# A hybrid decoder step on one core: new orders at the end of layer b's input projection and at three places near the head of a stage

## The diff under test

Prompt tile 0 is loaded from ACT's queue, as the first thing that ACT does, and no longer from SP's. In projection a, for the first pair alone, DVE does `partial_2(0, 0)` ahead of `rotate(at + 1)` and `partial_2(0, 1)` ahead of S4. In prompt attention a, step 1 has its scores in banks 4 to 7, so that PE needs no mask for them; step 2 waits for the masks of step 0 alone, and the first turn waits for those of step 1. In projection b, the sample unit of columns 5 is the first of the ten, with the order of the functions swapped to match; ACT's copies of the sample's keys and values move from the fifth unit to the seventh, behind the chunk copy there; the key tokens go ahead of the hidden product of the values, and on ACT the key tokens' square ahead of the values' Silu.

```diff
@@ load_inputs @@
-    x_tile(0)
     sp.dma_start(B[:, 0], w[:, 0:HK, 0:WA]).then_inc(S.lasting_sem("pa_b11"), 16)
     x_tile(1)
@@ project_a_stage, scalar @@
+                act.dma_start(S.x[:, 0, :], S.dram["x_prompt"][0, 0:SEQ:TILES, :]).then_inc(S.s_x[0], 16)
                 act.wait_ge(s_gt, 1)
@@ project_a_stage, vector @@
                     rotate(at)
                     weight_sum_3(p)
                     norm(at + 2)
+                    if p == 0:
+                        partial_2(0, 0)
                     rotate(at + 1)
                     if p == 0:
+                        partial_2(0, 1)
                         dve.wait_ge(s_s2, 1)
                         nc.vector.tensor_tensor(S4, A12, S2, ALU.subtract).then_inc(s_s4, 1)
                     rotate(at + 2)
                     weight_sum_4(p)
-                    partial_2(p, 0)
-                    partial_2(p, 1)
+                    if p:
+                        partial_2(p, 0)
+                        partial_2(p, 1)
                     bottom_right(p, 0)
@@ attend_a_stage @@
-        SC = [S.wide[0], S.wide[1]]
+        def score_banks(p):
+            return [S.wide[2], S.wide[3]] if p == 1 else [S.wide[0], S.wide[1]]
@@ turn(p) @@
                     pe.wait_ge(s_e, 2 * p + 1)
+                    if p == 0:
+                        pe.wait_ge(s_m, 4)
@@ scores(p) @@
-                    if p:
+                    SC = score_banks(p)
+                    if p == 2:
+                        pe.wait_ge(s_m, 2)
+                    elif p > 2:
                         pe.wait_ge(s_m, 2 * p)
@@ project_b_stage @@
-    last_units = [unit(c, t, "plain") for c, order in ((5, range(TILES + 1)), (7, (TILES, *range(TILES)))) for t in order]
+    last_units = [unit(c, t, "plain") for c, order in ((5, (TILES, *range(TILES))), (7, (TILES, *range(TILES)))) for t in order]
@@ compress(i), tensor @@
                     if i == 8:
+                        C.tokens(pe, 0)
                         for quarter in range(4):
                             C.hidden(pe, 1, quarter)
-                        C.tokens(pe, 0)
@@ linear(u), scalar @@
-                    for f in functions if u.t % 2 == 0 else functions[::-1]:
+                    for f in functions if u.t % 2 else functions[::-1]:
@@ last_units, scalar @@
-                    if u.v == 4:
+                    i = u.v - 1
+                    if i == 1:
+                        act.wait_ge(s_rot, NQK)
+                    if 1 <= i < 8:
+                        C.copy_out(act, i - 1, 1)
+                    if i == 5:
                         act.wait_ge(s_ev, len(turned))
                         nc.scalar.activation(T.kT[:, :, :, :], KT[:, :, :, SEQ:TOK], ACT.Copy)
...
-                    i = u.v - 1
-                    if i == 1:
-                        act.wait_ge(s_rot, NQK)
-                    if 1 <= i < 8:
-                        C.copy_out(act, i - 1, 1)
...
                     if i == 8:
+                        C.act_finish(act, 0)
                         C.silu(act, 1)
-                        C.act_finish(act, 0)
```

More of the change, by code:

```diff
@@ L1140, in mask @@
                         dve.wait_ge(s_sc, 2 * p + e + 1)
-                        nc.vector.tensor_tensor_reduce(probs[i], SC[e][:, 0:W0], tables[t % 2][:, :], -SCALE, 3e38,
+                        nc.vector.tensor_tensor_reduce(probs[i], score_banks(p)[e][:, 0:W0], tables[t % 2][:, :], -SCALE, 3e38,
                                                        ALU.add, ALU.min, low[:, i:i + 1]).then_inc(s_m, 1)
```

## The program it belongs to

```
layer a:  u = rms_norm(x, g) @ w_in_a            # q, k, v for three dilated windows, and z
          q, k = rope(rms_norm(q)), rope(rms_norm(k))
          three windowed attentions, merged by their softmax denominators
          x = x + (out * silu(z)) @ w_out_a
layer b:  u = rms_norm(x, g) @ w_in_b            # q, six key/value parts, 48 gates (sigmoid), z
          compressed keys and values: chunks of 32 tokens -> silu(chunk @ w1 + pe) @ w2, keys normed
          three attentions (compressed, selected blocks, window), weighted by the gates
          x = x + (out * silu(z)) @ w_out_b
```

## Where the time went without the edit

| | us |
|---|---|
| median of 3 runs | 1164.32 |
| lowest and highest | 1163.28, 1166.26 |
| the profiled execution, its own time | 1165.58 |
| its span in the trace | 1163.8 |
| PE busy (7742 matmul instructions) | 1098.3 (94% of the span) |
| DVE, ACT, POOL busy | 612.4, 411.8, 384.9 |

### One profiled run, no edit

One profiled execution on the slowest core, in us unless ns is written; L12 is line 12 of the kernel. 1 busy time (PEld: TensorE's weight loads), 2 busy tenths in 40 slices (PEclk: granted clock), 3 DMA queues, 4 the chain that ended last, 5 costly groups with the idle time before them and its releaser, 6 DMA issues. The chain is left out here.

```text
span 1163.8 us, 21099 instructions
## 1 busy us (share of the span) xinstructions
PE 1098.3 (94%) x7742; PEld 671.6 (58%) x7742; DVE 612.4 (53%) x1349; ACT 411.8 (35%) x953; POOL 384.9 (33%) x443
## 2 busy tenths in 40 slices
PE   7899999999899999899999988999998989898898
PEld 4444444444577863455545576555557979696553
DVE  2676767423555741245556312666664455646464
ACT  4121212222566520222212342666664444434210
POOL 0465656100000000068643111545555635262000
PEclk9899999999999999999999998999999999999899
DMA  7444436657610898415688972402004967654911
GB/s 285 144 144 147 151 133 207 209 178 264 221 56 1 322 390 329 174 65 197 248 299 301 352 220 81 132 1 74 2 1 113 256 183 226 200 186 136 266 53 59
DMA packets 87640, 203.91 MB, mean 175 GB/s; under 512 B 9634, under 2 KB 37202, under 8 KB 86386
## 3 DMA queue, kind: packets, MB, share of 16 engines
q1 hardware_dynamic: 87538, 202.56, 52.9%
HBM read 189.75 MB, written 75.37 MB: 228 GB/s over the span
## 5 line engine op out<-in xcount | busy, mean ns | idle before, releaser
L516 PE MATMUL bank<-region,pa_row_sums 128*128 128x512 f32 x160 | 73.5, 614 | 3.7 <-DVE pa_partial L812 3.7
L516 PE MATMUL bank<-region,la_hT 128*128 128x512 f32 x160 | 73.0, 609 | 1.0 <-DMA region<-in_a_w_in 0.7
L1886 PE MATMUL bank<-region,lb_oT 128*128 128x512 f32 (+1 forms) x192 | 73.3, 535 | 0.4 <-DVE lb_oT L259 0.4
L751 POOL TENSOR_TENSOR pa_rstd<-pa_mean_square,consts 128x8 f32<-128x8 f32 (+1 forms) x27 | 46.8, 1734 | 72.2 <-DVE pa_mean_square L844 72.2
L2595 POOL TENSOR_TENSOR x<-cs_chunks_turned 128x496 f32<-128x496 f32 x32 | 40.0, 1251 | 92.3 <-ACT cs_chunks_turned L2682 57.6
L516 PE MATMUL bank<-x,la_hT 128*128 128x512 f32 x160 | 70.5, 593 | 0.0
L3044 POOL TENSOR_SCALAR ab_probs<-ab_probs,ab_rec,lb_gates 128x128 f32<-128x128 f32 (+3 forms) x96 | 58.3, 624 | 35.0 <-DVE ab_rec L3090 34.9
L2680 DVE COPY cs_chunks_turned<-bank 64x512 f32<-64x512 f32 x64 | 43.7, 683 | 36.4 <-PE bank L2536 36.0
L1109 POOL TENSOR_TENSOR la_z<-la_z,aa_rec 128x512 f32<-128x512 f32 x4 | 4.2, 1044 | 163.5 <-DVE aa_rec L1124 163.5
L2682 ACT ACTIVATE cs_chunks_turned<-bank 64x512 f32<-64x512 f32 x64 | 38.0, 593 | 54.5 <-PE bank L2536 54.1
L2939 PE MATMUL bank<-lb_kT,lb_qp 64*128 64x512 f32 (+3 forms) x256 | 55.4, 514 | 1.9 <-PEq L165 1.6
(11 more groups left out here) (440 smaller groups left out, 2403.8 us busy)
## 6 DMA issues: line engine op xcount, KB each, us to landing
region<-in_a_w_in SPq DMA_DIRECT2D x20, 1024.0 KB, 5.6
out_new_dil_s<-in_cache_dil SPq DMA_DIRECT2D x8, 2032.0 KB, 12.5
region<-in_cache_dil SPq DMA_DIRECT2D x13, 1024.0 KB, 12.9
region<-in_b_w_in SPq DMA_DIRECT2D x6, 2048.0 KB, 7.8
lb_qp<-in_cache_nsa_paged SPq DMA_DIRECT2D x32, 256.0 KB, 5.2
region<-in_cache_nsa_paged SPq DMA_DIRECT2D x32, 256.0 KB, 4.3
sb_sel_keys<-in_cache_nsa_paged SPq DMA_DIRECT2D x64, 128.0 KB, 3.2
sb_sel_values<-in_cache_nsa_paged SPq DMA_DIRECT2D x64, 128.0 KB, 3.7
```

The source lines that it names most:

```text
L516: ins = nc.tensor.matmul(bank[:, :], rows_[:, k, i * P:(i + 1) * P], weights_[:, k, :], start=(first and k == 0), stop=(k == HK - 1), skip ...
L751: nc.gpsimd.tensor_tensor(rstd[:, n % 2, 0:H], ms[:, n % 2, 0:H], S.const("half_power")[:, 0:H], ALU.pow).then_inc(s_rstd, 1)
L1886: ins = nc.tensor.matmul(u.bank[:, 0:n], hT[:, k, u.t * P:(u.t + 1) * P], weight_rows(u, k), start=(k == 0), stop=(k == KC - 1))
```

## A guess before measuring

PE, busy 94% of the span, was taken as the bound. Terms 1.1 + 6.4 + 0.1 + 3.6 + 2.3 = 13.5 us give 1152.1 from the profiled run, 1150.8 from the median; forecast 1151.5, range 1148.0 to 1156.5.

## Measured

Change in run time: -0.88%.

The changed kernel takes 1154.36 us (median of 4 runs, 1153.58 to 1154.47) against 1164.31 (4 runs): a ratio of 0.9912, 95% interval 0.9900 to 0.9925. The profiled execution takes 1154.26, with a span of 1152.5: 11.3 us less than the profiled execution before, where 13.5 had been forecast. The time is in the range, but not by the forecast's own sum: three terms came near what was worked out, one had the wrong sign, the clock took 3.2 us at two places where the sum had no loss to it, and it gave 3.0 us at another, which the forecast had only as a rival.

What follows compares the result with a forecast made beforehand.

Steps and rivals of the forecast that it cites:

- Tile 0 on ACT's queue: Start: first weight block lands sooner without the tile on SP's queue; 1.1 us gained, bounds 0.40 and 1.4.
- The lower bound: Start: SP issues the first weight block and all behind it 0.40 us earlier, taken as the least gain.
- the first rival: Start: DMA engines are the limit, so only the 0.40 issue step is gained; 0.7 less, 1152.2; chance 0.12.
- The last rival: Start: tile 0 waits behind SP's backlog, landing at about 25.4, PE 20 us later; 1173; chance 0.02.
- The partial sums first: Projection a, first pair: 3.5 us of PE's wait and 2.9 of low clock go; 6.4 together.
- Scores in other banks: Head of prompt attention a: PE's mask wait of 0.47 shrinks; 0.1 us gained, between minus 0.5 and 0.47.
- The ten plain products: Projection b: 1.9 us of wait for ACT's chunk copy and 1.7 of clock loss go; 3.6 together.
- The clock's half of it, 1.7: Projection b, behind the shortened chunk-copy wait: clock stays up, so its loss of 1.7 us goes.
- Key tokens first: End of projection b: value tokens start 2.2 us sooner, plus 0.1 from clock; 2.3, bounds 1.9 and 2.7.
- prompt attention b at the full level: Rival: shorter idle time ahead of the barrier keeps prompt attention b's clock up; 3 us more, 1148.5; chance 0.10.
- The sum: Whole kernel: the five terms add to 13.5 us gained; forecast time 1151.5.
- The clock gives nothing back: Rival, projections a and b: clock falls in the same places from other causes; 4.6 less gained, 1156.1; chance 0.12.

Runs made afterwards that it cites:

- s3: The changed kernel with the old head of prompt attention a (all scores in one pair of banks); 1153.62 us.
- b2: b1 with the changed kernel's head of prompt attention a (step 1's scores in other banks); 1152.88 us.
- b1: Changed kernel with tile 0 back on SP's queue, old head of prompt attention a, and identity and gain rows loaded from ACT's queue; 1153.17 us.
- p1: The kernel before with only the two partial sums of the first pair moved ahead of the rotations; 1160.01 us.
- p3: The kernel before with only the sample unit of columns 5 put first, function order swapped to match; 1164.66 us.
- p4: The kernel before with only ACT's key copies moved later, behind the second chunk copy from there; ratio 0.996 to 0.9993.
- p5: The kernel before with only the key tokens put ahead of the second chunk's values product; 1159.56 us.
- s1: The changed kernel with tile 0 issued again by SP, between gain rows and first weight block; 1154.69 us.

## Review

### Why the prediction was right, and where it was not

**Tile 0 on ACT's queue** (forecast 1.1 gained; 1.56 lost in the pair of profiles, about 1.4 over all): this is the step that failed. It said that the tile is issued "in time in which little else is being moved" and that "half a megabyte fewer has to land behind 1.93 for the same block to be complete". But the tile and SP's small loads move in the same microseconds, the sum of bytes moved from 2 to 7 stayed at 1.5 MB, and the block's parts, which had landed within 0.5 us of each other, came spread over 2.65. The lower bound, the issue step of 0.40, was no lower bound: nothing in the rows excluded a loss, and the bounds and the first rival left it out. The last rival has a loss, by a late tile; the tile was not late, but landed 0.5 sooner. The Trainium skill's rule, DMA: Bandwidth & Descriptors, section Issuing engines are not separate DMA queues, was nearer than my term: no bandwidth came from the second queue. The saving of issue time that it grants was there in the issues and did not reach the landing.

**The partial sums first** (6.4; measured 6.64, and 6.63 alone): right, gap and clock. The fall at 50 is in all four profiles without this part and in none of the ten with it.

**Scores in other banks** (0.1; 1.3 lost in the profile): the term itself is smaller than the runs can tell, as s3 and b2 against b1 show. The step that failed is a silent one: that the clock at this head stays as it was. It fell in all eight profiles that have the partial sums first and no filled idle time, and in none of the four without them, where it falls at 50 instead.

**The ten plain products** (3.6; measured 3.39): right in size, down to the wait forecast at about 1.3 and found at 1.41. The clock's half of it, 1.7, is not shown to be the edit's: p1 has it behind the old wait of 2.36. The credit was shared out wrongly between its edits in one way: the prose speaks of a tile and the sample that leave the way, but the copies are nearly all of it (p3, p4).

**Key tokens first** (2.3; measured 2.66): right, and the rival tied to it came true: prompt attention b at the full level, forecast at 3 and found at 2.96 (165.00 for 167.96). p5 shows that it can come with this part alone, though p3 and p4, without it, also take 1.7 and 1.6 less there than the kernel before, by shorter falls.

**The sum.** 13.5 was forecast and 11.3 came. Start -1.56, partial sums 6.64, prompt attention a -1.32, sample attention a -1.87, projection b 6.04, prompt attention b 2.96, rest 0.44 make 11.3. So the two clock gains that were forecast came, but 3.2 were lost to the clock at two places, and 3.0 were found at a third. That the sum is only 2.2 off is in part luck: the start fell 2.7 short of its term and the two losses were not in the sum, and the 3.0 made up for half of that. "The clock gives nothing back" was put as one rival and "prompt attention b at the full level" as another; they were parts of the same thing. Neither the forecast nor the rivals had it that a fall taken away can come back elsewhere.

What stays open is the rule by which a fall picks its place: why the clock kept up through the head of prompt attention a when it had fallen at 50, and not otherwise. The runs show the exchange, and that filling the idle time moves it on; they do not show its cause. The idle time just ahead is not all of it, by p1's 2.36 in projection b. Nor do they settle whether it matters when the work comes: s1 has the changed kernel's work 1.6 us earlier and keeps both falls, p1 comes to projection b 5.2 us earlier than the kernel before and has one fall less there. No version here beat the changed kernel by more than the runs of one kernel spread. The lowest median is b2's, 1152.88, 1.5 below the changed kernel's, and its own runs span 2.9. s1's two runs at 0.994 lie 0.9 to 2.3 us below the changed kernel's four, which were all granted 0.994, but in its other two the clock took that back.

### What to carry to other kernels

Price a change by the waits it removes, stage by stage, and keep the clock as an account of its own: take from it neither a full gain nor a full loss for one place, because in these profiles a fall that went at one place often came at another. A load moved to a second queue did not get out of the way of the first here: small loads that the first work waits for came 2 us or more later whenever a large load ran on the other queue, and with the tile on the second queue the last parts of the block came 1.4 us later. When two edits serve one wait, run each alone; here one of them was worth 0.2 us and the other 3.2.

### What the runs showed that was not expected

- One kernel's runs differ by the clock that they are granted more than by anything in the change's smaller terms: s1's spans are 1150.3 and 1150.9 at a mean of 0.994, and 1154.9 and 1155.8 at 0.988.
- Small loads beside a large one on another queue land 2 to 3.7 us late: PE has the gain rows at 5.16 and 5.22 with the tile on ACT's queue, at 6.25 with the block there, at 6.53 to 6.81 when they are there themselves, and at 3.03 to 3.17 when all is on one queue.
- At the start a later first product need not cost anything: eight products begun at 8.95 (b1) were done 0.8 sooner than eight begun at 8.13 (s1), because they came 0.43 us apart from the third on, and s1's only from the seventh, 0.85 apart before that.
- The same instructions behind the same idle time of 2.36 had a fall of the clock in the kernel before and none in p1.
